# Folding the two key halves in prompt attention, with scores in four 64 by 64 tiles

### What is the reference?

```python
# per block: 128 queries against the 128 keys before it and its own 128 keys
d = qi + 128 - ki                                  # distance, qi 0..127, ki 0..255
valid = (d >= 0) & (d < 128) & (blk * 128 - 128 + ki >= 0)
bias = where(valid, -slopes * d, -inf)
s = einsum('...qhgd,...khd->...hgqk', q, k) * 64 ** -0.5 + bias
mx = maximum(max(s, -1), sink)
p = exp(s - mx);  p = p / (sum(p, -1) + exp(sink - mx))
o = einsum('...hgqk,...khd->...qhgd', p, v)
y = (o * silu(z)) @ w_out
```

### Which lines change?

Both score blocks of a head are still biased. VectorE then takes, element by element, the larger of the two key halves into the second half (the masked one is -1e30 or so), and maximum, exp, scaling and transposes work on that half alone, 128 columns instead of 256. Both heads of a step are turned together, ahead of pv and scores; ScalarE copies the turned halves of both in one operation to `ptf`, and GpSimd spreads them out again into the two halves by a product with a 0/1 triangle (`tri`). The scores of each half block of 64 queries are made with the 192 keys that it can see, in its own quarter of the array.

```diff
@@ constants
+    c[:, C_TRI:C_TRI + P], c[:, C_TRI + P:C_TRI + 2 * P] = s > t, s <= t
@@ views
+        ptf = area(A0, "ptf").rearrange("p (x b q) -> p x b q", x=2, b=2)
+        tri = area(A0, "tri").rearrange("p (k q) -> p k q", k=2)
@@ GpSimd
+            pool.dma_start(area(A0, "tri"), const[:, C_TRI:C_TRI + 256]).then_inc(mask_in, 16)
+
+            def fold_out(m):
+
+                for x in range(16):
+                    dst = PT[x % 2].rearrange("p (b k q) -> p k b q", b=2, k=2)
+                    if x % 2 == 0:
+                        pool.wait_ge(ptf_done, val(0, 8, m, x // 2 + 1))
+                        if x:
+                            pool.wait_ge(pv_ready, val(0, 8, m, x // 2))
+                    pool.tensor_tensor(dst, ptf[:, x % 2].unsqueeze(1).broadcast_to([P, 2, 2, P]),
+                                       tri.unsqueeze(2).broadcast_to([P, 2, 2, P]), ALU.mult).then_inc(pt_done, 1)
...
                 caches(r + (c + 1))
+                fold_out(it)
...
@@ TensorE
                         kk = kT if j // 2 == half else kS
-                        last = mm(MX[:, half, 256 * bl:256 * bl + 256], q0[hs, j, P * b:P * b + P],
-                                  kk[hs, P * b:P * b + 2 * P], start=True, stop=True)
+                        for c in (0, 64):
+                            last = mm(MX[c:c + 64, half, 256 * bl + c:256 * bl + c + 192], q0[hs, j, P * b + c:P * b + c + 64],
+                                      kk[hs, P * b + c:P * b + c + 192], start=True, stop=True)
                 last.then_inc(sc_ready, 1)
 
             def p_turn(m, x):
                 pe.wait_ge(pn_ready, val(0, 32, m, 2 * x + 2))
                 if x:
-                    pe.wait_ge(pt_done, val(0, 16, m, x))
-                for c in range(0 if x // 2 % 2 else 1, 4):
-                    last = tr(MX[:, 2, P * c:P * c + P], PP[x % 2][:, c // 2, P * (c % 2):P * (c % 2) + P], ident)
+                    pe.wait_ge(ptf_done, val(0, 8, m, x // 2))
+                for bl in range(2):
+                    at = 2 * P * (x % 2) + P * bl
+                    last = tr(MX[:, 2, at:at + P], PP[x % 2][:, bl, P:2 * P], ident)
                 last.then_inc(tr_ready, 1)
@@ TensorE, attend
                 if 12 <= p < 28 and p % 2 == 0:
                     p_turn(m, p - 12)
+                    p_turn(m, p - 11)
                 if p >= 14 and p % 2 == 0:
                     pv(m, (p - 14) // 2)
                 if 10 <= p < 26 and p % 2 == 0:
                     scores(m, (p - 10) // 2)
-                if 12 <= p < 28 and p % 2 == 0:
-                    p_turn(m, p - 11)
@@ ScalarE
-                            act.wait_ge(tr_ready, val(0, 16, m, x + 1))
-                            if x >= 2 and x % 2 == 0:
-                                act.wait_ge(pv_ready, val(0, 8, m, x // 2))
-                            lead = 0 if x // 2 % 2 else P
-                            fn(PT[x % 2][:, lead:], MX[:, 2, lead:], ACT.Copy).then_inc(pt_done, 1)
+                            if x % 2 == 0:
+                                act.wait_ge(tr_ready, val(0, 16, m, x + 2))
+                                if x:
+                                    act.wait_ge(pt_done, val(0, 16, m, x))
+                                fn(ptf, MX[:, 2, :].rearrange("p (x b q) -> p x b q", x=2, b=2),
+                                   ACT.Copy).then_inc(ptf_done, 1)
...
-                                pb = PP[x % 2][:, bl, :]
+                                pb = PP[x % 2][:, bl, P:PB]
@@ VectorE
+                chain(tt(pb[:, :, P:2 * P], pb[:, :, P:2 * P], pb[:, :, 0:P], ALU.max))
                 dve.wait_ge(sink_set, val(0, 16, m, x + 1))
-                dve.tensor_reduce(st[:, o:o + 2], pb, AX, ALU.max, negate=True).then_inc(pmax_ready, 1)
+                dve.tensor_reduce(st[:, o:o + 2], pb[:, :, P:PB], AX, ALU.max, negate=True).then_inc(pmax_ready, 1)
...
-                    q = pb[:, bl, 0:2 * P]
+                    q = pb[:, bl, P:2 * P]
```

More of the change, by code:

```diff
@@ L104 @@
 C_NEGD, C_NEGS = C_FIX, C_FIX + 768
-C_L0 = C_NEGS + 320
+C_TRI = C_NEGS + 320
+C_L0 = C_TRI + 256
 C_CM, C_SM, C_BM = C_L0, C_L0 + 128, C_L0 + 160
@@ L182 @@
               ("vks", 256), ("kout", P), ("ckT", 1024), ("cv", 1024), ("qs2", P + 16), ("pts", 512), ("ptn", 512),
-              ("os", P), ("sm", 32), ("tz", T), ("soft", 1540), ("negd", 768), ("negs", 320)])
+              ("os", P), ("sm", 32), ("tz", T), ("soft", 1540), ("ptf", 512), ("negd", 768), ("negs", 320), ("tri", 256)])
 A1 = offsets([("q", T), ("k", T), ("v", 2 * T), ("vtok", 4 * DV), ("wk", 4 * P), ("R", T), ("RB", TP), ("RS", 3 * TS), ("ksv", 3 * P), ("wks", 2 * P), ("wbh", 8), ("wbq", 16),
@@ L385, in trunk @@
                                                       sem("pexp_ready"), sem("pn_ready"))
-        tr_ready, pt_done, pv_ready = sem("tr_ready"), sem("pt_done"), sem("pv_ready")
+        tr_ready, ptf_done, pt_done, pv_ready = sem("tr_ready"), sem("ptf_done"), sem("pt_done"), sem("pv_ready")
         om_done, zg_done = sem("om_done"), sem("zg_done")
@@ L714, in store_kv @@
                     pool.dma_start(d, vks[0:TS, col:col + P]).then_inc(kv_stored, 16)
+            pool.wait_ge(mask_in, 48)
             caches(0)
@@ L731, in _ @@
             store_kv((None, GR - 1))
+            fold_out((None, GR - 1))
             pool.wait_ge(kv_stored, 32 + 64 * GR)
@@ L1941, in soft_sample @@
                 g = c if r is None else r + c
-                dve.wait_ge(mask_in, 32)
+                dve.wait_ge(mask_in, 48)
                 dve.wait_ge(ss_ready, val(0, 1, m, 1))
@@ L2058, in layer0 @@
                                 attend(m, attend_points(e, i))
-            LOOP_D = 4 + 3 + 16 * (1 + 1)
+            LOOP_D = 4 + 3 + 16 * (2 + 1)
             layer0("l0p", it0, None)
```

### What does the profiler show before the change?

The page is one execution under the profiler, slowest core; times in us unless marked ns, Lnnn a source line. Parts: engine busy times, 40 slices in busy tenths (PEclk is TensorE's granted clock), DMA queues, the critical chain, the costliest instruction groups (busy, mean ns, idle before and its releaser), DMA issues.

```text
span 2114.8 us, 36417 instructions
## 1 busy us (share of the span) xinstructions
PE 2064.1 (98%) x15579; PEld 1801.1 (85%) x15579; DVE 921.4 (44%) x1415; ACT 665.7 (31%) x1156; POOL 55.7 (3%) x95
## 2 busy tenths in 40 slices
PE   5999999999999999989999999999999999999998
PEld 2589999999999656669999999999999999985676
DVE  3544736456374322245552525343444435363223
ACT  3224534444353212245222223222222222241221
POOL 0000000000000100000000000000000000001000
PEclk8999999999999999999999999999999999999999
DMA  9972112221211878745222231313232223228522
GB/s 361 397 256 103 62 65 87 76 82 62 81 61 61 309 279 317 302 175 191 81 104 83 76 124 43 134 69 120 83 120 83 100 78 106 83 99 336 214 80 104
DMA packets 57600, 298.44 MB, mean 141 GB/s; under 512 B 6248, under 2 KB 6656, under 8 KB 30256
## 3 DMA queue, kind: packets, MB, share of 16 engines
q1 hardware_dynamic: 47760, 252.33, 32.1%
q0 software_dynamic: 8976, 43.57, 5.9%
q10 hardware_dynamic: 720, 0.36, 0.1%
HBM read 277.19 MB, written 23.11 MB: 142 GB/s over the span
## 4 chain that ended last, share of the span: by engine, by line
PE 96%; DMA 1%; DVE 1%; ACT 1%; issue 0%; DVEq 0%; ACTq 0%
PE PJ L853 57%; PE PJ L1115 15%; PE MX L1045 3%; PE PJ L1137 2%; PE PJ L880 2%; PE MX L974 2%; PE MX L1081 1%; PE MX L983 1%; PE MX L997 1%; PE MX L822 1%; DMA obuf<-in_w_front 1%; PE MX L1284 1%; PE MX L1272 1%; DMA gT<-in_g_T 1%; PE MX L1287 1%; PE MX L1247 0%
## 5 line engine op out<-in xcount | busy, mean ns | idle before, releaser
L853 PE MATMUL PJ<-h_hi,w_hi 128*128 128x272 f32 x3200 | 674.8, 292 | 0.0
L853 PE MATMUL PJ<-h_hi,w_lo 128*128 128x272 f32 x3200 | 662.3, 288 | 0.0
L853 PE MATMUL PJ<-h_lo,w_hi 128*128 128x272 f32 x3200 | 660.0, 288 | 0.0
L853 PEld LDWEIGHTS PJ<-h_hi,w_hi 128*128 128x128 f32 x3200 | 502.6, 188 | 17.1 <-issue 13.7
L853 PEld LDWEIGHTS PJ<-h_lo,w_hi 128*128 128x128 f32 x3200 | 502.6, 188 | 0.0
L853 PEld LDWEIGHTS PJ<-h_hi,w_lo 128*128 128x128 f32 x3200 | 500.0, 189 | 0.0
L1832 DVE TENSOR_TENSOR w_lo<-raw,w_hi 128x2048 fp32r<-128x2048 f32 x94 | 215.4, 2291 | 300.0 <-ACT w_hi L1386 299.6
L1115 PE MATMUL PJ<-w_hi,h_hi 128*128 128x512 f32 x448 | 183.3, 409 | 0.0
L1386 ACT ACTIVATE w_hi<-raw 128x2048 fp32r<-128x2048 f32 x94 | 179.3, 1908 | 9.4 <-PE PJ L880 7.8
L1115 PE MATMUL PJ<-w_hi,h_lo 128*128 128x512 f32 x448 | 176.5, 394 | 0.0
L1115 PE MATMUL PJ<-w_lo,h_hi 128*128 128x512 f32 x448 | 176.2, 393 | 0.0
(11 more groups left out here) (364 smaller groups left out, 2075.1 us busy)
## 6 DMA issues: line engine op xcount, KB each, us to landing
arena<-in_w_ada SPq DMA_DIRECT2D x64, 1024.0 KB, 6.5
raw<-in_w_in_mlstm SPq DMA_DIRECT2D x52, 1024.0 KB, 4.9
raw<-in_w_in_attn SPq DMA_DIRECT2D x36, 1024.0 KB, 4.9
obuf<-in_w_front SPq DMA_DIRECT2D x32, 1024.0 KB, 8.3
raw<-in_w_out_attn SPq DMA_DIRECT2D x16, 1024.0 KB, 8.5
raw<-in_w_out_mlstm SPq DMA_DIRECT2D x16, 1024.0 KB, 4.9
obuf<-in_w_in_mlstm SPq DMA_DIRECT2D x12, 1024.0 KB, 8.4
arena<-in_state_C POOLq DMA_DIRECT2D x8, 1024.0 KB, 6.7
```

The lines of the kernel that those rows point to most:

```text
L853: last = mm(PJ[:, 2 * pair + f, 0:HT], w, h[:, k, HT * f:HT * f + HT], start=(k == 0 and n == 0), stop=(k == KT - 1 and n == 2))
```

### How fast was the old version?

| | |
|---|---|
| measured time, median of 3 | 2118.84 us |
| profiled execution, its own time | 2116.39 us |
| its span in the trace | 2114.8 us |
| TensorE busy | 2064.1 us (98%) |
| VectorE busy | 921.4 us (44%) |
| ScalarE busy | 665.7 us (31%) |
| GpSimd busy | 55.7 us (3%) |
| scores matmuls (L974) | 36.3 us busy |
| transposes (L983) | 224, 36.6 us busy |
| pv matmuls (L997) | 31.3 us busy in either half of the array |
| exp (L1486), 128 of 128x257 | 64.3 us, 504 ns each |
| bias (L1980), 64 of 128x512 | 47.6 us, 743 ns each |
| maximum (L1984), 64 of 128x514 | 44.1 us, 689 ns each |
| scaling (L1992), 128 of 128x256 | 39.6 us, 352 ns each |

### What happened to the run time?

Change in run time: +0.45%.

The kernel takes 2127.28 us after the change (median of 6 runs, 2126.38 to 2128.63), against 2118.41 us before beside it: ratio 1.0045, 95% interval 1.0035 to 1.0055, so 8.9 us slower. The profiled execution took 2126.86 us with a span of 2125.3 us, 10.5 us more than before.

What follows compares the result with a forecast made beforehand. TensorE bounds the prompt attention; after the change most of its saving becomes waiting on a loop through the other engines. From 2118.8 us, 5 us kept and 11 us of GpSimd waits gave about 2124 us, range 2106 to 2135 us.

Steps and rivals of the forecast that it cites:

- TensorE loses work, about 24 us: Prompt attention on TensorE: fewer transposes, joined groups and four score tiles save 24 us over 32 steps.
- Scores fell from 1.06 to 0.81 us a step as forecast: TensorE's scores: four tiles of 192 columns save perhaps 0.25 us of 1.06 us a step.
- 0.75 was forecast: TensorE's attention work per step: transposes were to save 0.5 us and scores perhaps 0.25 us.
- the second turn, moved ahead of pv and scores, would wait for the second normalisation: TensorE wants the second normalisation some 2 us earlier; VectorE lacks room every other step, so most saving becomes waiting.
- The loop without GpSimd: Loop through softmax, exp, w_hi, w_lo, turn, pv and gates: 17.95 us, against 17.84 us for two steps before.
- the added maximum: VectorE's softmax, per head: a maximum of about 0.42 us and 0.12 us gap, less 0.27 us reduce; +1.1 us over four.
- the shorter exp and scaling: In the loop, exp and scaling on half the columns return about 0.6 us, leaving 15.55 us for that part.
- Second turn, pv and gates: The rest of the loop, on TensorE and VectorE: 2.4 us added to 15.55 us.
- the maximum would wait for GpSimd's products: VectorE's maximum waits for one GpSimd multiply a loop, 0.75 us by VectorE's own operation; 11 us, thought likelier than not.
- Fifteen loops: Prompt attention: the number of loops in which the maximum was to wait for a GpSimd multiply, 11 us together.
- What the rest of the groups gives back: Ends of the groups and the last group's lighter loop keep perhaps 5 us of TensorE's saving.
- Its direction: Whole kernel: slower, chance 0.45, against 0.36 faster and 0.19 same.

### Why the time came out 8.9 us longer, and where the prediction was off

The main cause is a loop through the other engines. The folding takes work from TensorE, which bound the prompt attention, and adds to a loop that had almost no room: VectorE's softmax and ScalarE's exp, ScalarE's `w_hi` and VectorE's `w_lo` for the projection, the next softmax, TensorE's second group of transposes (the second turn), pv, and back to VectorE. That loop is now 18.96 us long, where TensorE needs 16.74 us for the same two steps and took 17.84 us before. Three things make it so long, and taking away any one of them made the kernel faster than before (about 2118 us): with the second turn back behind pv and scores it took 2111.9 us, with GpSimd's products left out 2105.69 us, with the element by element maximum left out 2096.12 us.

- That TensorE loses work, about 24 us, was right in kind and somewhat too large: with the maximum left out, so that nothing holds TensorE up, the kernel was 21.5 us faster than before. Scores fell from 1.06 to 0.81 us a step as forecast; with the four tiles alone the kernel took 2111.51 us, 6.2 us less. With the maximum left out, the attention work of two steps fell by 1.46 us, or 0.73 us a step where 0.75 was forecast. But the 48 projection matmuls behind it then took 6.20 us instead of 6.02: they now follow scores, and behind scores they took 6.22 us in the kernel before, too (at 198.16 us). The forecast had no term for these 0.18 us a step. On the other side, TensorE's wait of 0.85 us for ScalarE's copy at the end of each of the four groups went as well, 3.4 us that it hadn't counted.
- That the second turn, moved ahead of pv and scores, would wait for the second normalisation, and most of the saving turn into waiting, was right. The transposes waited 18.2 us for VectorE's scaling. With the second turn alone put back it waited no more, and the loop, closing through the first turn, fell to 18.20 us.
- The loop without GpSimd was forecast at 17.95 us and is 17.58 us, measured with the products left out. From the first bias to the last scaling it is 15.28 us there (232.80 to 248.08), not 15.55. The step that was mis-sized is the added maximum, put at 0.54 us a head with a gap of 0.12 us, or 0.27 us net of the shorter reduce. Bias and reduce had such a gap between them before, so that the maximum adds only 0.46 us: from one head's bias to the next it is 1.67 us (232.80 to 234.47), 0.20 us more than the 1.47 us before (232.56 to 234.03), and over four heads 0.8 us and not 1.1. What the shorter exp and scaling return, put at 0.6 us, is the remaining 0.55 us. Second turn, pv and gates take 2.30 us and not 2.4. GpSimd apart, the folding in its new order is thus no loss but a gain of 12 us (2105.69 us).
- That the maximum would wait for GpSimd's products was right, but counted once a loop at 0.75 us. It waits in both steps: 1.22 and 1.10 us against 0.43 us, 1.46 us a loop. Between the kernel with and without products the loop differs by 1.38 us. By the forecast's own terms the loop would have been 17.95 and 0.75, 18.70 us; it came to 18.96 us. The two errors go opposite ways and in part cancel.
- Fifteen loops were counted; there are twelve, three in each of the four groups. Nine of them last 1.12 to 1.21 us longer than two steps before (the one of 19.87 us taken without what the clock cost it) and three 0.36 us, about 11.4 us in sum. The forecast's 11 us were fifteen loops at 0.75 us, too many at too little, and left out the 0.11 us by which its own loop exceeded two steps; that the two sums agree is luck. What the rest of the groups gives back, before the first loop and after the last, was put at 5 us and is about 4.4 us by the sum below.
- One term was missing: TensorE's clock. The granted clock of the kernel before is 1.00 throughout prompt attention; after the change it fell to the lower of its two levels, 1.2 instead of 2.4 GHz, in four stretches. Each began between about the start of a second turn and 1.4 us after it, where the two turns of the pair had waited 1.2 us and 0.6 us:

```profile
249.87 0.44 PE L1004 MATMUL MX<-fix,arena 128*128 128x128 f32 x2 [1.23 <-DVE arena L2014]
250.91 0.69 PE L1004 MATMUL MX<-fix,arena 128*128 128x128 f32 x2 [0.60 <-DVE arena L2014]
```

Windows of the kernel after (us, TensorE busy, weight loads, VectorE, ScalarE, GpSimd, granted clock, DMA share, GB/s):

```profile
230.00:250.00 20.00, 17.31 (x165) 15.58 (x166) 14.70 (x33) 8.45 (x30) 6.70 (x4) 1.00 0.15 54
250.90:254.30 3.40, 3.39 (x30) 2.23 (x30) 0.84 (x2) 0.79 (x3) 1.06 (x1) 0.51 0.00 0
254.30:270.00 15.70, 15.12 (x138) 14.11 (x134) 11.84 (x24) 6.87 (x23) 5.62 (x4) 1.00 0.21 69
```

In the middle window pv took 1.48 us instead of 0.83 and the scores 1.45 instead of 0.88. Where VectorE bound anyway most of it vanished; it shows as one loop of 19.87 us and one end of a group of 9.97 us instead of 8.47, about 2.4 us in the profiled execution. The four stretches of prompt attention, from the first scores of a group to its last pv, went from 313.7 to 323.1 us in sum: 9.4 us. The loops add 11.4 us and the clock 2.4 us, so that 4.4 us were given back elsewhere. The six executions after the change have a mean granted clock of 0.989 to 0.992, against 0.992 to 0.994 for the kernel before, so the clock seems to have fallen in the others too; what that cost them isn't known. The Trainium skill ("TensorE: Matmul & The Clock Gate", Part 1) says that the clock gate is set by how busy TensorE has been recently; the waits ahead of each fall agree with it, though other turns with the same waits (at 230.85 and 231.90 us, 1.18 and 0.61 us) were followed by no fall. With the second turn put back, where a first turn waited up to 1.33 us and the second not at all, the clock stayed at 1.00.

The forecast of 2124 us (its sum, 2118.8 - 5 + 11, makes 2124.8) thus missed 3 of the 9 us. Its terms were off by more, each way: the size of GpSimd's wait, the loop without it, the number of loops and the clock. Its direction, held at 0.45 against 0.36 for a faster kernel, and its cause hold; that the number came so near is in part luck.

### What carries over to other kernels?

Before work is taken off the engine that binds, follow the longest way that leads from one of its outputs back to its next input through the other engines, with everything that stands in order ahead on each of them (here `w_hi` and `w_lo` of the projection), and compare its length with the time between the two points after the saving. Moving a consumer forward in its engine's list shortens that way's allowance as surely as a slower producer does: the same folding with the second turn left where it was took 2111.9 us. And an idle GpSimd is no free helper for VectorE's operations on two SBUF operands: look at what runs beside them.

### What did the hardware show that was not expected?

- VectorE's maximum with two operands in SBUF and GpSimd's product hold each other up, in both directions. The maximum took 1.22 us instead of 0.43 and ended 0.3 us after the product it met; a product begun during VectorE's `w_lo` took 2.91 us instead of 1.28; and a GpSimd product of a single element per partition took 1.81 us when it met `w_lo`, against 0.19 us alone. The bias, which reads one operand from SBUF and one from PSUM, took 0.75 us with or without a product beside it. The Trainium skill ("SBUF — State Buffer", section "Who interferes with whom") says that a VectorE instruction with two SBUF inputs contends with a GpSimd instruction that reads SBUF, and that one with at most one, outside the modes that use two ports, does not; the trace agrees in both.
- GpSimd's product of 512 elements, spread over both operands, takes 1.28 to 1.30 us where it was not begun during such an operation of VectorE.
- Score matmuls in four 64 by 64 tiles of 192 columns, with twice the number of matmuls, take 0.81 us a step against 1.06 us in two tiles of 256 columns. That is 0.76 of the time, near the ratio of the columns, 0.75. So the four tiles run side by side (two at a time, twice the matmuls would have taken half as long again), and the additional weight loads cost almost no time on the path.
